# Eight plain products in place of seven Strassen-Winograd products for one pair of up-projection tiles, and the first two down-projection tiles interleaved

### Which function is being tuned?

```python
D_MODEL, D_FF, CONV_W = 1024, 2816, 3
def conv_ffn(h, hist, w_up, conv_w, conv_b, w_down):
    L = h.shape[1]
    up = h @ w_up                                   # (L, 2 * D_FF)
    full = jnp.concatenate([hist, up], axis=1)
    conv = conv_b + full[:, 0:L] * conv_w[0]
    for j in range(1, CONV_W):
        conv = conv + full[:, j:j + L] * conv_w[j]
    gate, val = jnp.split(conv, 2, axis=-1)
    return (jax.nn.silu(gate) * val) @ w_down, full[:, -(CONV_W - 1):]
x = x + (merged @ w_out)
x = x + conv_ffn(rmsnorm(x, norm_ffn_g), cache_ffn_conv, ...)
y = rmsnorm(x, norm_final_g)
```

### Which lines change?

On n=1 of j=0 the seven products become eight plain block products (`PLAIN`: weight form, input form, bank, semaphore), with the two extra operands A21 (a weight block) and B12 (an input quarter, split into the place of form 1 until form 1 is made). ACT copies the four banks out (`plain_out`), where DVE evicted with sums. The order on DVE, ACT and POOL follows: the sums of j=1 that DVE made go to POOL, ahead of the low part of input form 0. The terms of the other n=1 forms move behind the plain products. Down tiles 0 and 1 run together, slot by slot, in four banks (`down_first`); the first half of tile 1's weights is loaded with tile 0's, into a place of its own, the second halves in between the slot loads; the low parts of both second halves are made on DVE, the others on POOL. Behind `gated(0)` DVE goes on as before with the low parts for j=2, `evict_c22` of j=1 and `plain_low_first(1, 6)`; behind the last lines of `sync` come, as before, the two residual loads, the final gain and the weights of tile 2.

```diff
+PLAIN = ((0, 0, 0, 2), (A21, 0, 1, 3), (0, B12, 2, 0), (A21, B12, 3, 1), (4, 4, 0, 5), (6, 4, 1, None), (4, 5, 2, 4), (6, 5, 3, 6))
+draw_early = at("down_raw_early", [P, NF // 2, P], S + 16896)
...
     def tensor(pe):
-        for i in range(PRODUCTS):
-            product(0, i, 1)
+        for step, (w, f, b, done) in enumerate(PLAIN):
+            pe.wait_ge(*((a21_lo, 1) if w == A21 else plain_lo(0, w)))
+            pe.wait_ge(*form_lo(1, f))
+            if step == 1:
+                pe.wait_ge(xn_done, KD + 12)
+            if step in (2, 3):
+                pe.wait_ge(xn_done, KD + 16)
+            three_pass(pe, by_n(1)[:, b], (lambda q: wv[:, w, 0, q], lambda q: wv[:, w, 1, q]),
+                       (lambda q: form(1, f, 0)[:, q], lambda q: form(1, f, 1)[:, q]), (0, CH), first=step < 4,
+                       ks=range(4), onto=step >= 4).then_inc(plain_mm if done is None else up_mm[done], 1)
...
+        def down_first():
+            for k in range(NF):
+                for t in range(2):
+                    if k == 0:
+                        if t == 0:
+                            pe.wait_ge(u2_out, 2 * NF - 1)
+                        pe.wait_ge(*up_evict(LAST, "c21_0" if t else "c11_0"))
+                    for c in range(2):
+                        mm = block(t, k, c)
+                    if k == LAST:
+                        mm.then_inc(d_mm, 1)
+                    elif k == NF // 2 - 1 and t:
+                        mm.then_inc(first_half, 1)
...
-        for t in range(2 * KD):
+        down_first()
+        for t in range(2, 2 * KD):
             down(t)
...
     def gpsimd(pool):
+        pool.wait_ge(a21_hi, 1)
+        pool.tensor_tensor(wv[:, A21, 1], a_block(0, 1, 0), wv[:, A21, 0].bitcast(F32), ALU.subtract).then_inc(a21_lo, 1)
+        sum3(1)
+        sum1(1)
-X_LOW_POOL = (0, 1)
+X_LOW_POOL = (0, 4)
         for f in X_LOW_POOL:
             x_low(f)
...
     def scalar(act):
         copy_u2(0, 0)
         hists(0)
-        x_high(1, 0)
-        x_high(1, 5)
-        copy_p1(0, 1)
+        for f in (0, B12, 4, 5):
+            x_high(1, f)
+        w_high(1, 0)
+        plain_out("c11_1", 0, up_mm[5], 2)
+        w_high(1, 1)
+        w_high(1, 2)
+        plain_out("c21_1", 1, plain_mm, 1)
         x_high(1, 1)
         x_high(1, 2)
+        plain_out("c12_1", 2, up_mm[4], 2)
+        plain_out("c22_1", 3, up_mm[6], 2)
...
     def vector(dve):
         norm_inv(1, 1)
         dve.wait_ge(inv_done, 4)
-        for k in range(KD):
+        for k in range(4):
             x_norm1(k, 1)
+        for k in range(4, KD):
+            x_norm1(k, 0)
+        x_low(1, B12)
+        for k in range(4, KD):
+            x_norm1(k, 1)
+        evict_c11(0, 0)
+        x_low(1, 5)
+        evict_c12(0, 0)
+        evict_c21(0, 0)
+        plain_low_first(1, 0)
         term(1, 1)
         term(1, 2)
+        w_low(1, 1)
+        x_low(1, 1)
+        w_low(1, 2)
+        x_low(1, 2)
+        sum_first(1, 3)
+        term(1, 3)
+        w_low(1, 3)
+        x_low(1, 3)
+        term(1, 4)
+        plain_low_first(1, 4)
+        sum_first(1, 5)
+        evict_v(1, 0)
+        tap(0, 0, 1)
+        evict_v(1, 1)
+        w_low(1, 5)
+        x_low(1, 6)
         tap(0, 0, 0)
         tap(0, 1, 1)
         tap(0, 1, 0)
         gated(0)
...
         gated(LAST)
-        a_low(0, 12)
-        last_low()
-        for k in range(13, LAST):
+        for k in range(5, 10):
             a_low(0, k)
         down_low_first(0)
+        for k in range(10, 12):
+            a_low(0, k)
+        down_low_first(1)
+        for k in range(12, 15):
+            a_low(0, k)
+        last_low()
+        for k in range(15, LAST):
+            a_low(0, k)
         y_sum(0)
-        down_low_first(1)
...
     def sync(sp):
         for k in range(LAST):
             load_act(0, k)
-            if k == 3:
-                load_down(0, 1)
-        load_down(1, 1)
-        load_down(1, 0)
+            if k in (15, 18):
+                load_down(k // 18, 1)
         act_store(LAST)
         sp.wait_ge(last_lo, 1)
         sp.wait_ge(act_st, 16 * NF)
```

More of the change, by code:

```diff
@@ L2331 @@
 SUM_LO = {1: 1, 2: 2, 3: 3, 5: 4}
[L2332 to L2334 removed]
+B12 = 7
+X_HIGH = ((0, 4, 5, 1, 2, 3, 6), (0, B12, 4, 5, 1, 2, 3, 6))
+X_LOW = ((0, 1, 2, 4, 3, 5, 6), (B12, 5, 1, 2, 3, 6))
+X_LOW_POOL = (0, 4)
+A21 = 1
+PLAIN = ((0, 0, 0, 2), (A21, 0, 1, 3), (0, B12, 2, 0), (A21, B12, 3, 1), (4, 4, 0, 5), (6, 4, 1, None), (4, 5, 2, 4), (6, 5, 3, 6))
+FIRST_OUT = ("c11_1", "c21_1", "c12_1", "c22_1")
 OUT_TILES, OUT_STEPS = 2 * KD - 2, 2 * KD
 EVICTS = ("v0", "c22_0", "v1", "c22_1", "c11_0", "c11_1", "c12_0", "c12_1", "c21_0", "c21_1")
[L2337 removed]
+EVICTS_FIRST = ("v0", "c22_0", "c11_0", "c12_0", "c21_0")
+EVICTS_SECOND = ("v0", "v1", "c22_0", "c22_1") + EVICTS[4:]
 TILES_OUT = ((0, 128), (128, 128), (256, 128), (384, 128), (512, 32), (544, 128), (672, 128), (800, 128), (928, 96), (1024, 64))
@@ L2386, in form @@
     def form(n, f, h):
+        if f == B12:
+            return xv1a[:, 1, h]
         return xv0[:, f, h] if n == 0 else xv1a[:, f, h] if f < 4 else xv1b[:, f - 4, h]
@@ L2440, in up_evict, with p1_copied, bank_read @@
     def up_evict(j, name):
-        return evicted, 10 * j + (EVICTS if j else EVICTS_FIRST).index(name) + 1
+        if j == 0 and name in FIRST_OUT:
+            return first_out, FIRST_OUT.index(name) + 1
+        order = (EVICTS_FIRST, EVICTS_SECOND)[j] if j < 2 else EVICTS
+        return evicted, (10 * j - 5 if j else 0) + order.index(name) + 1
+    def p1_copied(j, n):
+        return p1_out, 2 * j + n if j else 1
+    def bank_read(j, name, n):
+        if j == 0 and n:
+            name = {"c21": "c22", "c11": "c21"}.get(name, name)
+        return up_evict(j, f"{name}_{n}")
     def form_lo(n, f):
@@ L2454, in down_lo, with down_raw, down_loaded, down_high_count @@
     def down_lo(t, h):
-        return (d_lo_first, h + 1) if t == 1 else (d_lo, (2 * t - 2 if t else 0) + h + 1)
+        if t < 2:
+            return (d_lo_first, t + 1) if h else (d_lo, t + 1)
+        return d_lo, 2 * t - 1 + h
+    def down_raw(t, h):
+        return draw_early if (t, h) == (1, 0) else draw[1 if (t, h) == (0, 1) or t > 1 and h else 0]
+    def down_loaded(t, h):
+        if (t, h) == (1, 0):
+            return early_ld, 16
+        if down_raw(t, h) is draw[1]:
+            return draw_ld[1], 16 * max(t, 1)
+        return draw_ld[0], 16 * (t + 1)
+    def down_high_count(t, h):
+        return (t + 2 * h if t < 2 else 2 * t + h) + 1
     def down_done(t):
         return (k_free, NF) if t == 7 else (d_mm, t + 1 if t < 7 else t)
+    def down_banks(t):
+        b = 2 * t if t < 3 else (t + 1) % 2 * 2
+        return bank[:, b:b + 2, 0:CH]
     def y_added(j):
@@ L2497, in load_down @@
         def load_down(t, h):
-            if t == 0:
-                sp.wait_ge(*((d_lo, 1) if h else (w_lo, 4 * NF)))
+            if t == 0 and h == 0:
+                sp.wait_ge(w_lo, 4 * NF)
+            elif t == 0:
+                sp.wait_ge(up_mm[6], 2 * NF)
             elif t == 1:
-                sp.wait_ge(*((up_mm[6], 2 * NF) if h else (d_lo, 2)))
+                if h:
+                    sp.wait_ge(d_lo, 1)
+            elif t == 2:
+                sp.wait_ge(*((d_lo_first, 1) if h else (d_lo_first, 2)))
             else:
@@ L2535, in sync @@
                 sp.wait_ge(*plain_lo(LAST, 6))
+                load_down(1, 0)
                 load_down(0, 0)
@@ L2622, in gpsimd @@
             plain_low(j, 6)
-        for t in range(2 * KD):
-            if t != 1:
-                for h in range(2):
-                    down_low(t, h)
+        for t in range(2):
+            if t:
+                pool.wait_ge(up_mm[4], 2 * NF)
+            down_low(t, 0)
+        for t in range(2, 2 * KD):
+            for h in range(2):
+                down_low(t, h)
     def tensor(pe):
@@ L2659, in product @@
             pe.wait_ge(*up_w_ready(j, i))
-            if j == 0:
+            if j < 2:
                 pe.wait_ge(*form_lo(n, i))
-                if i < 2 and n == 0:
+                if i < 2 and n == 0 and j == 0:
                     pe.wait_ge(x_sum, 2 * KD + 1 + i)
@@ L2691, in tensor, with block @@
                     product(j, i, n)
-        def down(t):
[L2694 to L2710, removed]
+        def block(t, k, c):
+            half, d = divmod(t, KD)
+            if d == 0 and c == 0:
+                pe.wait_ge(*((last_lo, 1) if half == 0 and k == LAST else (act_lo, LAST * half + k + 1)))
+            if k in (0, NF // 2) and c == 0:
+                pe.wait_ge(*down_lo(t, k // (NF // 2)))
+            return three_pass(pe, down_banks(t)[:, c], (lambda k: wd[t % 2][:, 0, k], lambda k: wd[t % 2][:, 1, k]),
+                              (lambda k: slot(k, 0), lambda k: slot(k, 1)), (c * CH, CH), first=k == 0, last=k == LAST, ks=[k])
+        def down_first():
+            for k in range(NF):
+                for t in range(2):
```

(133 more changed lines are left out.)

81 lines of the change are left out of this document (30 added, 51 removed).

### What did one profiled run look like?

How to read it: one execution, slowest core, us unless ns; L and a number is a source line. 1 busy time by engine, 2 the same in 40 slices (tenths; PEclk the granted TensorE clock), 3 DMA queues, 4 the chain that set the end, 5 groups by cost and what they waited for, 6 DMA issues and landing times.

```text
span 1848.3 us, 31265 instructions
## 1 busy us (share of the span) xinstructions
PE 1793.1 (97%) x12557; PEld 1743.0 (94%) x12557; DVE 1141.7 (62%) x1787; ACT 612.1 (33%) x1148; POOL 769.4 (42%) x502
## 2 busy tenths in 40 slices
PE   7999999999989999999999989999999998999997
PEld 7999999999989989999999989999999998999997
DVE  6788653888885546543573788777777777203201
ACT  4210123556541111140012435444444444314412
POOL 4554434333356356322224214555445552242431
PEclk9999999999999999999999999999999999999999
DMA  8744739677624554346554222232222316635431
GB/s 274 208 130 137 253 136 252 164 185 178 174 83 141 124 113 104 70 170 230 188 178 140 89 64 71 78 98 71 71 71 71 96 57 205 213 95 196 143 95 49
DMA packets 290577, 252.54 MB, mean 137 GB/s; under 512 B 60193, under 2 KB 261901, under 8 KB 289986
## 3 DMA queue, kind: packets, MB, share of 16 engines
q1 hardware_dynamic: 276306, 219.34, 40.9%
q10 hardware_dynamic: 14128, 31.21, 4.8%
HBM read 169.56 MB, written 76.48 MB: 133 GB/s over the span
## 4 chain that ended last, share of the span: by engine, by line
PE 56%; DVE 6%; DMA 2%; issue 2%; ACT 1%; POOL 1%; SPq 0%; ACTq 0%; DVEq 0%; POOLq 0%
PE bank L156 51%; DMA down_raw<-in_w_down 1%; DMA gate<-gate_scratch 1%; DVE merged L2305 1%; PE bank L1993 1%; PE bank L2002 1%; PE bank L2022 1%; PE bank L2020 1%; DVE conv L3143 1%; DVE prod L2298 1%; DVE x_forms L3063 0%; PE bank L1987 0%; PE bank L2021 0%; POOL up_forms L2598 0%; POOL down_w L2608 0%
## 5 line engine op out<-in xcount | busy, mean ns | idle before, releaser
L156 PE MATMUL bank<-act_hi,w_hi 128*128 128x364 f32 (+1 forms) x1296 | 437.0, 337 | 2.4 <-PEq L86 1.6
L156 PE MATMUL bank<-act_lo,w_hi 128*128 128x364 f32 (+1 forms) x1296 | 426.8, 329 | 0.0
L156 PE MATMUL bank<-act_hi,w_lo 128*128 128x364 f32 (+1 forms) x1296 | 426.5, 329 | 0.0
L156 PE MATMUL bank<-x_forms,up_forms 128*128 128x272 f32 x1848 | 258.4, 289 | 4.6 <-DVE part_v L3111 2.9
L156 PEld LDWEIGHTS bank<-act_hi,w_hi 128*128 128x128 f32 x1296 | 244.7, 189 | 8.2 <-issue 4.3
L156 PEld LDWEIGHTS bank<-x_forms,up_forms 128*128 128x128 f32 x1848 | 242.2, 188 | 5.8 <-issue 3.0
L156 PEld LDWEIGHTS bank<-act_lo,w_hi 128*128 128x128 f32 x1296 | 244.6, 189 | 0.6
L156 PEld LDWEIGHTS bank<-act_hi,w_lo 128*128 128x128 f32 x1296 | 244.1, 188 | 0.0
L2608 POOL TENSOR_TENSOR down_w<-down_raw,down_w 128x1408 fp32r<-128x1408 f32 x30 | 96.4, 3234 | 175.1 <-ACT down_w L2879 175.1
L2598 POOL TENSOR_TENSOR up_forms<-up_w_raw,up_forms 128x512 fp32r<-128x512 f32 x60 | 88.2, 1470 | 190.7 <-ACT up_forms L2821 190.7
L156 PE MATMUL bank<-act_e,down_w 128*128 128x272 f32 x1152 | 159.8, 288 | 6.2 <-DVE act_e L3158 3.9
(11 more groups left out here) (368 smaller groups left out, 3270.5 us busy)
## 6 DMA issues: line engine op xcount, KB each, us to landing
w_raw<-in_w_in SPq DMA_DIRECT2D x44, 512.0 KB, 4.8
up_w_raw<-in_w_up SPq DMA_DIRECT2D x44, 512.0 KB, 5.0
down_raw<-in_w_down SPq DMA_DIRECT2D x32, 704.0 KB, 4.7
gate<-gate_scratch ACTq DMA_DIRECT2D x24, 544.0 KB, 3.8
act_scratch<-ffn_act SPq DMA_DIRECT2D x22, 544.0 KB, 4.8
gate_scratch<-gate_out ACTq DMA_DIRECT2D x48, 182.0 KB, 2.6
w_raw<-in_w_out SPq DMA_DIRECT2D x14, 512.0 KB, 4.2
act_e<-act_scratch SPq DMA_DIRECT2D x23, 272.0 KB, 5.2
```

What stands on the lines that cost most here:

```text
L156: mm = pe.matmul(out, w(k), x(k)[:, c0:c0 + cn], start=first and k == ks[0] and n == 0, stop=last and k == ks[-1] and n == 2, skip_group_c ...
```

### How fast was the old version?

| what | value |
|---|---|
| median of 3 runs | 1849.76 us (1847.54 to 1850.19) |
| profiled execution's own time | 1850.05 us |
| its span | 1848.3 us |
| PE busy | 1793.1 us, 97% |
| DVE / ACT / POOL busy | 1141.7 / 612.1 / 769.4 us |
| down-projection and up-projection matmul line L156 on the chain that ended last | 51% |

### What was expected?

Both places were taken as PE-bound on average, with holes ending at waits the change moves rather than removes. 1849.8 + 0 (first pair) + 1 (down start) = 1850.8 us, range 1845 to 1855.5 us.

### Faster or slower?

About level: a run takes 0.27% more time than it did.

The changed kernel takes 1854.6 us (median of 12 runs, 1852.93 to 1858.34) against 1849.3 us before (12 runs): ratio 1.0027, 95% interval 1.0018 to 1.0036, that is 5.0 us slower (3.3 to 6.7). The point forecast was 1850.8 us and the range 1845 to 1855.5 us; "within 0.2%" was given the largest chance, and the measured change lies just outside, on the slow side.

The account below looks back on a forecast made before the run.

Parts of the forecast that it names:

- within 0.2%: Whole kernel: no change of over 0.2%, chance 0.48, against 0.24 for faster and 0.28 for slower.
- the residuals start no sooner, perhaps 1 us later: Down start: the last slot's split comes after two more slots and both weight halves on DVE; residuals perhaps 1 us later.
- the holes are gathered into one wait ahead of tile 2: 1 us lost: Down start: interleaving mostly removes holes between slots, about 9 us, but they become one wait; 1 us lost.
- The same cost had been counted at the other place: Product 6 of j=1: PE restarts at a lower clock after its wait, counted as 2.4 us.
- the plain products end j=0 5 us earlier, then PE stands at product 6, perhaps 6 us, and it nets 0: Up-projection, j=0 to j=1: about 5 us won, then perhaps 6 us wait and 2.4 us low clock; net 0.
- the forecast of 2 us either way: Up-projection half: net 0, between 2 us gained and 2 us lost.
- DVE is full, so its work ends the wait: Product 6 of j=1: DVE, 11.96 of 12 us busy, must finish its queue before c22's eviction and the last low part.
- the one with the chance of 0.28: Whole kernel: slower by over 0.2%, chance 0.28.

Follow-up runs that it names:

- the plain products alone: Kernel before with only the up-projection half: eight plain products for j=0 n=1, new orders on ACT, DVE and POOL; 1852.08 against 1850.17 us, ratio 1.0005.
- the down part alone: Kernel before with only the down-projection half: down tiles 0 and 1 interleaved, weights placed anew; 1852.5 us, ratio 1.0010.
- the copies of u2 first: Changed kernel with ACT's two copies of u2 of the last j ahead of the high parts of down tiles 0 and 1; ratio to before 1.0027.
- the short taps with the evictions first: Changed kernel, three j=0 convolution taps cut to 16 columns, DVE's low parts of j=2 behind the c22 evictions; ratio to before 1.0011.

### Why was the prediction right, and where its sizes were off?

**The main cause.** The changed kernel is 5.0 us slower (3.3 to 6.7) because the time that PE wins or loses ahead of down tile 2 hardly counts there: tile 2's weights are queued behind the residuals, and the residuals go out only when DVE has split the last activation slot. From the issue of the residuals to tile 2's first matmul it took 23.7 to 24.1 us in all seven kernels that kept that order, early or late as PE was. In the changed kernel the residuals went out 3.1 us later than before, and PE, which had closed its small holes, stood 9.05 us at once and restarted at the low clock, 1.5 us more. Together (tile 2 starts 2.9 us late) that is the 4.5 us by which the profiled execution ends late, counted from the first up-projection product. With tile 2's two weight loads put ahead of the residuals and nothing else altered, the changed kernel took 1844.1 us, 7.6 us less than the kernel before (4.6 to 10.4); the wait was gone. The place in on-chip memory for the first of these loads had been free 7.9 us before it went out in the changed kernel, and 1.7 us before it in the kernel before, where PE waited 1.28 us for tile 2.

The Trainium skill, "DMA: Bandwidth & Descriptors", section "Queues, rings and completion order", says that on each DMA engine descriptors are consumed in ring order. The constant 23.7 to 24.1 us, and its going when the two loads were put ahead, agree with it.

**The step "the residuals start no sooner, perhaps 1 us later"** had the right mechanism and too small a size: 3.1 us. The split of the last slot now stands behind the low parts of two weight halves on DVE, the second of which waited 1.50 us for its weights from HBM. Before, the split was done at 1571.20 and the issue came at 1574.46, when the store of the last activation had landed. That slack of 3.26 us hid lateness, and the change used it up. Counted from the first up-projection product, the split came 1.9 us later with the plain products alone, 3.8 us with the down part alone and 6.3 us with both; the residuals went out 0.5, 0.6 and 3.1 us later. This is why the halves of the change do not just add up in the traces: the plain products alone end 0.3 us late, the down part alone 2.4, both together 4.5. (By measured times 0.9 and 1.9 us against 5.0, with intervals wide enough that the sum can't be told from them.)

**The step "the holes are gathered into one wait ahead of tile 2: 1 us lost"** was right in kind, the wait was 9.05 us, but left out what the wait costs behind it. From tile 2 to the end every kernel with the long wait took 251.5 to 252.0 us, and the three without it 249.6 to 249.9. So at least 1.5 us were missing from the sum. The same cost had been counted at the other place. PE's waits between the slots were 5.4 us, not about 9; slow matmuls beside them (12 in 2.44 us from 1573.33, usually 1.5) may have been counted in.

**The step "the plain products end j=0 5 us earlier, then PE stands at product 6, perhaps 6 us, and it nets 0"** had the right path, but its own terms do not add to nothing: 5 us won, 6 us of wait and 2.4 us of low clock leave 3.4 us lost. Measured were 4.6 us won, a wait of 8.36 us, 2.1 us of low clock (24 matmuls in 5.12 us, usually 3.0), and two small waits of 1.27 and 1.18 us of the kernel before gone: the first product of j=2 starts 3.2 us late. Alone, this half measured 0.9 us slower (0.7 faster to 2.6 slower), inside the forecast of 2 us either way, because the slack at the down start hides most of it. The prediction did not name that slack here, so this net came out partly by luck.

**The step "DVE is full, so its work ends the wait"** was half the reason. When three taps, 3.8 us of DVE work, were cut to 16 columns, the wait fell by only 1.1 us. When in addition the two weight low parts of j=2, which come over POOL and ACT, were moved behind the evictions, it fell from 7.24 to 3.46 us. DVE's order and two chains of nearly the same length end this wait together. Which of the two would matter without the cut taps was not tried.

**What the prediction did not name:** ACT converts the early weights of tiles 0 and 1 ahead of the copies that product 5 of the last j waits for, and stood 8.00 us for their DMA. PE waited 1.87 us there (0.95 before) and ran 24 matmuls in 4.6 us in place of 3.1. Putting the copies first removed both and moved the total by nothing (ratio to before 1.0027 again), since tile 2's start did not move.

The total was inside the range, 3.8 us above the point. By the measured ratio (0.27% slower, interval 0.18 to 0.36%) the likeliest case, "no change of over 0.2%", did not come; the one with the chance of 0.28, slower by more, did. What was missing from the sum were 2.1 us of later residuals and 1.5 us of clock.

### What carries over to other kernels?

Before closing holes on the busiest engine, follow the next transfer or eviction that it must meet and ask what issues it; if that is not the engine itself, all that is won comes back there as one long wait, with a slow restart on top. Look for such a transfer standing in a queue behind larger ones that are needed later: here 10 us hung on the place of two loads. And test several cuts against the mark where they meet, since three edits here (the plain products alone; the copies of u2 first; the short taps with the evictions first) moved PE's arrival at the first down tile by 3.2 to 3.6 us and the start of tile 2 by 0.2 to 0.8 us.

### What did the runs show of the hardware?

- The granted clock fell after waits that look short, and their length alone does not decide. Behind a PE wait of 1.87 us ahead of product 5 of the last j, 12 matmuls started 2.31 us apart from the next 12 (1551.02 to 1553.33) where 1.51 is usual; behind waits of 1.28 us (kernel before, ahead of tile 2) and 1.60 us (changed kernel, until 1567.90) it was 1.57 and 1.60, and behind one of 1.97 us (the kernel with short taps and evictions first, until 1564.70) it was 1.62. After the 8.36 and 9.05 us waits it was 2.88 and 2.86 us, twice the usual within 5%. The Trainium skill, "TensorE: Matmul & The Clock Gate", section "The HAM clock gate", has two states, 2.4 GHz and half of it; the trace agrees, 240 against 126 ns from one matmul to the next.
- One long wait cost time behind it: the span behind down tile 2 was 1.5 to 2.5 us longer in the five kernels with a wait of 8.6 to 9.8 us than in the three without. Small holes were not free either: in the kernel before, 12 matmuls took 2.44 us from start to start (1573.33 to 1575.77, usually 1.5) behind holes of 2.37 and 0.43 us. Which of the two is cheaper for the same time lost was not tried.
- DVE's pair of products with silu's result (128x1024 and 128x64) took 1.36 us in the kernel before where POOL stood still (from 1568.39) and 3.36 us where POOL worked beside it (from 1116.68); in the changed kernel it took 3.30 us from 1120.95. POOL's sum of 128x512 took 1.29 us at 1082.46 in the changed kernel and 2.24 us at 1121.93, beside that pair. Both were slower when they worked side by side; no run moved one of them alone to show the cause.
